# The residual sums behind two output products, moved from VectorE to GpSimd

## The chip, the cores and the metric

The kernel runs on one core of a Trainium2 chip. The metric is the time of one execution on the device in microseconds (us), here the median of three runs.

## What is computed

Two transformer blocks, one behind the other, on 512 tokens of width 1024 in float32, with 16 meta tokens in front (528 columns in the first mixer). What matters here is how a layer of the first block ends and how the next one begins:

```
def first_block(...):
    h = concatenate([meta, x])
    for layer in range(DEPTH):                  # 2: a gated delta rule mixer, then an attention
        hn = rmsnorm(h, pre_norm[layer])
        y = gdn_mixer(hn, ...) or mla_mixer(hn, ...)      # each ends in "... @ w_out"
        h = h + rmsnorm(y, post_norm[layer])    # the residual sum
    return h[:, N_META:]
```

The second block (a gated linear attention and a differential attention beside each other, then a feed-forward net) takes `h` and starts with `rmsnorm(x) * (1 + scale) + shift`.

## The kernel before

Features lie on the 128 partitions and tokens along the columns, so a layer's activations are KD = 8 tiles of 128 x 528 or 128 x 512. The residual `h` is the buffer `res` (`hT`, and `hx` for its 512 real tokens). `scr` is scratch memory, `hn_all` holds the output product (`yT`, `yq`), and `ring` holds four slots for weights. Every engine has a program written out by hand in which order and waits are fixed: a block for SyncE (L2114), TensorE (L2195), ScalarE (L2510) and VectorE (L2769). `s[...]` are semaphores; `up(name, n)` gives the semaphore and the count to wait for. GpSimd has no program of its own.

An output product is made by four helpers that both layers share, with n = "g" for the mixer and n = "m" for the attention:

- `gemm_out_pe` multiplies tile by tile into PSUM (L444, and for the attention L760 with its own loop).
- `gemm_out_act` copies each tile out (L480) and squares it (L483), and turns the mean of squares into a reciprocal root with Ln and Exp (L487, L488); each of the two needs a table load.
- `gemm_out_dve` adds up the squares (L495, L498), waits for the root, and then does for each of the eight tiles a scaling (L504: product x gain x root, into `gtmp`) and a residual sum (L514: `res` += `gtmp`). One scaling is issued ahead, so the order is scaling 0, scaling 1, sum 0, scaling 2, sum 1 and so on. Each sum counts up `gres` or `mres`.

In the mixer the residual was written to memory early, since the mixer uses its buffer, and is read back (L2190, semaphore `h_in`); the VectorE waits for that before the sums (L509).

What comes next waits for the sums one by one. Behind the mixer, ScalarE squares residual tile k (L852) when `gres` has reached k + 1, TensorE forms the mean of squares (L654), ScalarE makes the root (L854, L855), VectorE scales the residual (L956, L959), and TensorE starts on the projections (L663). Behind the attention it is the same with L1618 (waits for `mres`), L1297, L1620 to L1622, L1816 and, with a step on ScalarE between (L1627), L1326. There VectorE also does six small operations on the modulation (L1803 to L1808) and a memset (L1810) that waits for all eight sums, and SyncE waits for all eight before it loads the next weights (L1227, L1230).

Of the kernel before, what the change touches and what calls it, by code (L numbers as in the profile page):

```python
# [13 lines left out]
ALU = mybir.AluOpType  # L14
# [5 lines left out]
KD = D // P  # L20
SEQ = 512
N_META = 16
L = SEQ + N_META
# [173 lines left out]
def two_blocks(nc, t):  # L197

    ctx = ExitStack()
    with ctx:  # L200
        def sb(name, n):
            return ctx.enter_context(nc.sbuf_tensor(name, [P, n], F32))

        def sem(name):
            return ctx.enter_context(nc.semaphore(name))
# [3 lines left out]
        res = sb("res", KD * L)  # L209
# [16 lines left out]
        hT = res[:, :].rearrange("p (k n) -> p k n", k=KD)  # L226
# [9 lines left out]
        def col(name, k=0):  # L236
            at = VEC_ROWS[name][0] + k
            return COLS[:, at:at + 1]
# [119 lines left out]
        for i_ in range(QK_HEADS):  # L358
            for l_ in range(1, 7):
                for part_ in range(2):  # L360
                    SIDE += [(x, n_) for x, n_, _, b_ in beside(i_, l_, part_) if b_ == (KD if x in DENSE else 1)]
            SIDE += scan_side(i_)
# [31 lines left out]
        def gate_no(name, n):  # L394
# [11 lines left out]
            sg_d fo0 fo1 fo_mm xo_d xo_tr ob_d out_st go_t csil_z rev rr km_d h_out h_in""".split()  # L406
        s = {n: sem(n) for n in names}
        s.update({n: s[old] for n, (old, _) in REUSED.items()})

        def up(name, n):  # L410

            return s[name], n + REUSED.get(name, (None, 0))[1] + (name in CREDITED)
# [14 lines left out]
        block = ctx.enter_context(nc.Block())  # L427
# [46 lines left out]
        gtmp = scr[:, SCR_N - 8 * L:SCR_N].rearrange("p (k n) -> p k n", k=KD)  # L474
# [15 lines left out]
        def gemm_out_dve(dve, n, gain, y, h, width):  # L490
            acc_ = gacc[:, 0:width]
            for m in range(KD):
                dve.wait_ge(*up(n + "o_sq", m + 1))
                if m == 0:
                    ins = nc.vector.tensor_copy(acc_, gsqb[0][:, 0:width])  # L495
                else:
                    dve.wait_ge(*up(n + "o_acc", m))
                    ins = nc.vector.tensor_tensor(acc_, acc_, gsqb[m % 2][:, 0:width], ALU.add)  # L498
                ins.then_inc(s[n + "o_acc"], 1)
            dve.wait_ge(*up(n + "o_rstd", 1))  # L500
            dve.wait_ge(*up(n + "out_ev", KD))

            def scaled(m):
                nc.vector.scalar_tensor_tensor(out=gtmp[:, m, 0:width], in0=y[:, m, :], scalar=col(gain, m),  # L504
                                               in1=grs[:, 0:width], op0=ALU.mult, op1=ALU.mult).then_inc(s[n + "o_t"], 1)

            scaled(0)
            if n == "g":
                dve.wait_ge(*up("h_in", 16))  # L509
            for m in range(KD):  # L510
                if m + 1 < KD:
                    scaled(m + 1)
                dve.wait_ge(*up(n + "o_t", m + 1))
                nc.vector.tensor_tensor(h[:, m, :], h[:, m, :], gtmp[:, m, 0:width], ALU.add).then_inc(s[n + "res"], 1)  # L514


        hx = hT[:, :, N_META:L]
# [432 lines left out]
        def mla_dve(dve):  # L950
# [44 lines left out]
            for n in range(MLA_HEADS):  # L995
# [10 lines left out]
                dve.wait_ge(*up("pv", n + 1))  # L1006
                V.tensor_tensor(oq[:, n, :], PS[:, 6, :], zs_b[n % 2], ALU.mult).then_inc(s["ogm"], 1)
            gemm_out_dve(dve, "m", "post1", yq, hx, SEQ)


# [111 lines left out]
        for n_, (_, w_, kind_) in enumerate(IN_SLOTS):  # L1122
            for m_ in range(6 if kind_ in ("gv", "dv") else max(w_ // P, 1)):
                IN_TILES.append((n_, kind_, m_, seen.get(kind_, 0)))
                if kind_ not in ("gv", "dv"):
                    seen[kind_] = seen.get(kind_, 0) + 1
            if kind_ in ("gv", "dv"):
                seen[kind_] = seen.get(kind_, 0) + 1
# [1637 lines left out]
            b2_act(act)  # L2766


        @block.vector  # L2769
        def _(dve):  # L2770
            nonlocal dve_link
# [269 lines left out]
            out_scale(QK_HEADS - 1)  # L3041
            out_gate(QK_HEADS - 1)
            gemm_out_dve(dve, "g", "post0", yT, hT, L)
            mla_dve(dve)
            b2_dve(dve)
# [24 lines left out]
```

## Time and profile before

| | before |
|---|---|
| median of 3 runs | 2382.87 us (2379.72 to 2386.46) |
| the profiled execution, its own time | 2391.3 us |
| its span in the trace | 2389.5 us |
| TensorE busy | 2237.2 us, 94% |
| VectorE busy | 961.0 us, 40% |
| ScalarE busy | 745.3 us, 31% |
| GpSimd busy | 0.2 us, 4 instructions |

In the rows below PE is TensorE's matmul and PEld its weight load, DVE is VectorE, ACT is ScalarE, POOL is GpSimd and SPq the queue of SyncE. L504 is line 504 of the kernel. PEclk is the clock that TensorE was granted, as a share of full speed. A chain of waits is followed back from the last instruction, at each step to what released it. Busy times of TensorE are modelled, and spans on POOL are rough.

### The profile page before, as it was taken

Reading aid. Unit: us, or ns where it says so; the run is one execution under the profiler, and the core shown is the slowest. Engines: PE = TensorE matmul, PEld = TensorE weight load, DVE = VectorE, ACT = ScalarE, POOL = GpSimd, SP = SyncE. Lnnn points to the kernel's source line nnn. Section 1 sums busy time; section 2 is a strip of 40 time slices with the busy share of each in tenths; the row PEclk is TensorE's granted clock in tenths of the full one; section 3 lists DMA queues with packets and bytes.
Section 4 is the critical chain, followed back from the end, with each engine's and each line's share of the span. In section 5 each row is a group of like instructions: output and inputs, shape, how many; then the busy total and the mean of one; then the engine's idle time right before and its main releaser. Section 6 shows DMA issues by size and latency. Waiting matters only on the chain.

```text
span 2389.5 us, 42768 instructions
## 1 busy us (share of the span) xinstructions
PE 2237.2 (94%) x19095; PEld 1624.7 (68%) x19095; DVE 961.0 (40%) x1821; ACT 745.3 (31%) x1378; POOL 0.2 (0%) x4
## 2 busy tenths in 40 slices
PE   6799999999998898899999998989999898999999
PEld 5587877777777687555555544465576447888888
DVE  1554545445535301333333301664245525456532
ACT  4434343344343201334434302623434411000000
POOL 0000000000000000000000000000000000000000
PEclk9899999999999899999999999999999898999999
DMA  5123122222211232111112220311000213333230
GB/s 184 37 72 91 55 72 73 66 75 66 65 55 55 70 104 71 31 31 54 39 31 67 53 70 0 111 38 46 27 18 1 71 36 94 96 88 89 84 115 18
DMA packets 200624, 150.41 MB, mean 63 GB/s; under 512 B 16360, under 2 KB 198122, under 8 KB 200058
## 3 DMA queue, kind: packets, MB, share of 16 engines
q1 hardware_dynamic: 200442, 147.69, 20.8%
q8 instruction: 151, 2.47, 0.5%
q14 instruction: 31, 0.25, 0.0%
HBM read 143.41 MB, written 4.26 MB: 62 GB/s over the span
## 4 chain that ended last, share of the span: by engine, by line
PE 88%; DVE 6%; ACT 3%; issue 2%; DMA 1%; SPq 0%; DVEq 0%; ACTq 0%
PE PS L2268 14%; PE PS L1536 11%; PE PS L1564 6%; PE PS L444 5%; PE PS L698 5%; PE PS L760 5%; PE PS L1317 4%; PE PS L1326 3%; PE PS L1319 3%; PE PS L1496 2%; PE PS L704 2%; PE PS L821 2%; PE PS L741 2%; PE PS L742 2%; PE PS L2389 1%
## 5 line engine op out<-in xcount | busy, mean ns | idle before, releaser
L2268 PE MATMUL PS<-hn_all,ring 128*128 128x264 f32 x1536 | 414.1, 405 | 6.2 <-issue 5.1
L2268 PEld LDWEIGHTS PS<-hn_all,ring 128*128 128x128 f32 x1536 | 284.7, 196 | 56.0 <-issue 9.3
L444 PE MATMUL PS<-big,ring 128*128 128x264 f32 x512 | 117.1, 393 | 2.4 <-DMA ring<-in_gdn_w_out 2.4
L698 PE MATMUL PS<-hn_all,ring 128*128 128x512 f32 x256 | 115.0, 592 | 0.0
L444 PEld LDWEIGHTS PS<-big,ring 128*128 128x128 f32 x512 | 99.2, 194 | 20.3 <-issue 2.8
L760 PE MATMUL PS<-big,ring 128*128 128x512 f32 x256 | 111.2, 592 | 0.0
L1317 PE MATMUL PS<-ring,hn_all 128*128 128x256 f32 x384 | 96.1, 404 | 3.1 <-ACT scr L1762 2.5
L1536 PE MATMUL PS<-scr 128*128 128x256 f32 x352 | 85.0, 385 | 4.6 <-DVE scr L2027 4.6
L760 PEld LDWEIGHTS PS<-big,ring 128*128 128x128 f32 x256 | 48.2, 190 | 58.3 <-issue 57.7
L899 ACT ACTIVATE scr<-PS,scr 128x528 f32<-128x528 f32 (+1 forms) x64 | 34.6, 540 | 165.8 <-DVE scr L986 165.6
L1317 PEld LDWEIGHTS PS<-ring,hn_all 128*128 128x128 f32 x384 | 75.4, 202 | 15.8 <-issue 4.5
L1536 PE MATMUL PS<-hn_all,scr 128*128 128x256 f32 x352 | 83.6, 380 | 0.0
L698 PEld LDWEIGHTS PS<-hn_all,ring 128*128 128x128 f32 x256 | 47.5, 190 | 50.8 <-issue 46.4
L1326 PE MATMUL PS<-hn_all,ring 128*128 128x384 f32 (+1 forms) x224 | 72.3, 519 | 6.4 <-ACT hn_all L1627 5.3
L1536 PEld LDWEIGHTS PS<-scr 128*128 128x128 f32 x352 | 67.9, 193 | 14.7 <-DVE scr L2027 5.3
L498 DVE TENSOR_TENSOR scr<-scr 128x528 f32<-128x528 f32 (+1 forms) x14 | 9.8, 700 | 167.3 <-ACT scr L483 167.3
L1786 ACT ACTIVATE scr<-scr 128x512 f32<-128x512 f32 x22 | 13.8, 629 | 198.3 <-DVE scr L2047 198.3
L2815 DVE SCALAR_TENSOR_TENSOR scr<-scr,vecs 128x528 f32<-128x528 f32 x96 | 73.4, 765 | 2.3
L2579 ACT ACTIVATE scr<-PS,vecs 128x264 f32<-128x264 f32 x64 | 30.6, 477 | 140.0 <-PE PS L2268 139.9
L1319 PE MATMUL PS<-hn_all,ring 128*128 128x512 f32 x160 | 73.9, 608 | 0.0
L1536 PEld LDWEIGHTS PS<-hn_all,scr 128*128 128x128 f32 x352 | 67.3, 191 | 9.3
L480 ACT ACTIVATE hn_all<-PS 128x528 f32<-128x528 f32 (+1 forms) x16 | 9.7, 604 | 203.7 <-PE PS L444 108.9
(475 smaller groups left out, 3990.8 us busy)
## 6 DMA issues: line engine op xcount, KB each, us to landing
ring<-in_w_mod SPq DMA_DIRECT2D x24, 1024.0 KB, 5.4
ring<-in_gdn_w_in SPq DMA_DIRECT2D x16, 1024.0 KB, 5.5
ring<-in_w_in SPq DMA_DIRECT2D x12, 1024.0 KB, 5.5
hn_all<-in_w_ffn_in SPq DMA_DIRECT2D x22, 512.0 KB, 5.2
ring<-in_w_ffn_in SPq DMA_DIRECT2D x22, 512.0 KB, 5.3
ring<-in_mla_w_in SPq DMA_DIRECT2D x9, 1024.0 KB, 5.3
ring<-in_gdn_w_in SPq DMA_DIRECT2D x16, 512.0 KB, 5.2
ring<-in_gdn_w_out SPq DMA_DIRECT2D x8, 1024.0 KB, 6.6
```

Of the source, the lines that this page charges most:

```text
L444: ins = nc.tensor.matmul(PS[:, 2 * (m % 2) + h, 0:x.stop - x.start], wslot(m % 4, P, 16)[:, k, :], src[:, k, x], start=(k == 0), stop=(k = ...
L698: ins = mm(o, wz_pair(p)[:, k, j * P:(j + 1) * P], hq[:, k, :], start=(k == 0), stop=(k == KD - 1))
L704: ins = mm(o, wq_pair(p)[:, j, k, c:c + P], cq[:, k, :], start=(k == 0), stop=(k == 1))
L741: mm(scores(q)[:, a_:b_], qn_b[j][:, x], kn_b[j][:, a_:b_], start=True, stop=False)
L760: ins = mm(PS[:, MOUT[m % 2], :], wslot(m % 4, P, 16)[:, k, :], oq[:, k, :], start=(k == 0), stop=(k == 15))
L1317: ins = mm(PS[:, b, 0:256], xm[:, k, m * P:(m + 1) * P], w[:, k, :], **f)
L1319: ins = mm(PS[:, b, :], w[:, k, m * P:(m + 1) * P], xm[:, k, CTX:TOK2], **f)
L1326: ins = mm(PS[a:a + rows, b + h, 0:TOK2 // 2], w[:, k, m * rows:(m + 1) * rows], xm[:, k, h * TOK2 // 2:(h + 1) * TOK2 // 2], **f)
L1536: ins = mm(f_bank(u, q), a[:, k, :], b[:, k, :], start=(k == 0), stop=(k == 3))
L1564: ins = mm(PS[:, q, 0:QTR], a[:, k, :], b[:, k, :], start=(k == 0), stop=(k == KH - 1))
L2268: ins = mm(o, wslot(slot_, 256)[:, k, m * P:(m + 1) * P], hn[:, k, b * HALF:(b + 1) * HALF], start=(k == 0), stop=(k == KD - 1))
L2815: ins = V.scalar_tensor_tensor(out=acc[c % 2], in0=pre[c % 2][:, j:j + L], scalar=CONV[:, j, tile:tile + 1], in1=acc[c % 2], op0=ALU.mult, ...
```

## The change

The scalings stay on VectorE, now eight in a row. The sums, with their waits, go to a new program for GpSimd: for the mixer a wait for the read-back residual, then for each tile a wait for its scaling and the sum; behind it the same for the attention. What waits for the sums waits for the same counts of the same semaphores.

```
@@ gemm_out_dve
-            scaled(0)
+            for m in range(KD):
+                scaled(m)
+
+        def residual_pool(pool, n, h, width):
             if n == "g":
-                dve.wait_ge(*up("h_in", 16))
+                pool.wait_ge(*up("h_in", 16))
             for m in range(KD):
-                if m + 1 < KD:
-                    scaled(m + 1)
-                dve.wait_ge(*up(n + "o_t", m + 1))
-                nc.vector.tensor_tensor(h[:, m, :], h[:, m, :], gtmp[:, m, 0:width], ALU.add).then_inc(s[n + "res"], 1)
+                pool.wait_ge(*up(n + "o_t", m + 1))
+                nc.gpsimd.tensor_tensor(h[:, m, :], h[:, m, :], gtmp[:, m, 0:width], ALU.add).then_inc(s[n + "res"], 1)
...
+        @block.gpsimd
+        def _(pool):
+            residual_pool(pool, "g", hT, L)
+            residual_pool(pool, "m", hx, SEQ)
```

VectorE behind the mixer's output product, before (`go_t` counts scalings, `go_rstd` is the root, `mrstd` the root of the next norm):

```order
L498 TENSOR_TENSOR scr<-scr 128x528 [waits go_acc,go_sq] x7
L504 SCALAR_TENSOR_TENSOR scr<-hn_all,vecs,scr 128x528 [waits gout_ev,go_rstd]
L504 SCALAR_TENSOR_TENSOR scr<-hn_all,vecs,scr 128x528 [waits h_in]
L514 TENSOR_TENSOR res<-res,scr 128x528 [waits go_t]
L504 SCALAR_TENSOR_TENSOR scr<-hn_all,vecs,scr 128x528
L514 TENSOR_TENSOR res<-res,scr 128x528 [waits go_t] x2
L956 SCALAR_TENSOR_TENSOR scr<-res,vecs,scr 128x528 [waits mrstd]
```

The pair of a scaling and a sum in the middle stands there five more times. The same place on VectorE in the changed program, whose line numbers are one higher from here on:

```order
L498 TENSOR_TENSOR scr<-scr 128x528 [waits go_acc,go_sq] x7
L504 SCALAR_TENSOR_TENSOR scr<-hn_all,vecs,scr 128x528 [waits gout_ev,go_rstd]
L504 SCALAR_TENSOR_TENSOR scr<-hn_all,vecs,scr 128x528 x7
L957 SCALAR_TENSOR_TENSOR scr<-res,vecs,scr 128x528 [waits mrstd]
L957 SCALAR_TENSOR_TENSOR scr<-res,vecs,scr 128x528 x7
```

The sums and the wait for `h_in` are gone from it. GpSimd in the changed program, from its last start-up memset to its end:

```order
L3068 MEMSET const-uint8-127 128x1
L2770 UNCONDITIONAL_BRANCH [waits barrier_Pool_Activation_PE_DVE_SP_gather]
L515 ISA
L515 TENSOR_TENSOR res<-res,scr 128x528 [waits go_t,h_in]
L515 TENSOR_TENSOR res<-res,scr 128x528 [waits go_t] x7
L515 TENSOR_TENSOR res<-res,scr 128x512 [waits go_t] x8
```

Before, it ended with the memset. Now all sixteen sums stand there, and an ISA instruction ahead of them and of their first wait.

## Rows read from the trace of the kernel before

**Rows 1.** The page: busy times, and the chain that ended last by engine.
```profile
PE 2237.2 (94%) x19095; PEld 1624.7 (68%) x19095; DVE 961.0 (40%) x1821; ACT 745.3 (31%) x1378; POOL 0.2 (0%) x4
PE 88%; DVE 6%; ACT 3%; issue 2%; DMA 1%; SPq 0%; DVEq 0%; ACTq 0%
```

**Rows 2.** Chain of waits behind the mixer: start us, us, what.
```profile
949.71 1.45 DVE scr L504 x2
951.16 0.62 DVE res L514
951.78 0.68 DVE scr L504
...
958.95 0.63 DVE res L514
...
959.60 0.65 ACT scr L852
...
960.30 2.06 PE PS L654 x8
...
962.39 0.70 ACT scr L854
...
963.10 1.28 ACT L855
```

**Rows 3.** Chain of waits behind the attention.
```profile
1488.38 1.41 DVE scr L504 x2
1489.80 0.60 DVE res L514
1490.40 0.66 DVE scr L504
```

**Rows 4.** Windows: us, PE, PEld, DVE, ACT, POOL busy (count), PEclk, DMA, GB/s.
```profile
949.71:960.18 10.47, 7.51 (x24) 5.40 (x24) 10.47 (x16) 4.44 (x7) 0.00 (x0) 0.72 0.30 95
1488.38:1498.60 10.22, 7.45 (x12) 2.82 (x12) 10.22 (x17) 4.36 (x7) 0.00 (x0) 0.68 0.00 0
```

**Rows 5.** ScalarE's squares: busy us, mean ns | idle before, releaser; min/median/max ns.
```profile
L852 ACT ACTIVATE scr<-res 128x528 f32<-128x528 f32 x8 | 5.1, 644 | 6.1 <-DVE res L514 6.1
...
L1618 ACT ACTIVATE scr<-res x8: 629/630/632, 1490.4 to 1498.6; 128x512 f32<-128x512 f32 x8
```

**Rows 6.** Timeline of TensorE: start us, us, what, count [idle before].
```profile
952.51 9.84 PE L654 MATMUL PS<-scr,CT 128*128 128x264 f32 x32 [5.52 <-ACT scr L852]
```

**Rows 7.** VectorE's groups by line in both places: count | busy us, mean ns.
```profile
L504 DVE SCALAR_TENSOR_TENSOR scr<-hn_all,vecs,scr 128x528 f32<-128x528 f32 x8 | 6.1, 768 | 3.9 <-ACT scr L488 3.9
L514 DVE TENSOR_TENSOR res<-res,scr 128x528 f32<-128x528 f32 x8 | 5.6, 706 | 0.0
...
L504 DVE SCALAR_TENSOR_TENSOR scr<-hn_all,vecs,scr 128x512 f32<-128x512 f32 x8 | 5.9, 750 | 4.3 <-ACT scr L488 4.3
L514 DVE TENSOR_TENSOR res<-res,scr 128x512 f32<-128x512 f32 x8 | 5.4, 691 | 0.0
```

**Rows 8.** Timeline of GpSimd: the last of its four instructions.
```profile
0.33 0.10 POOL L3061 MEMSET const-uint8-127<- 128x1 uint8 x1
```

**Rows 9.** Windows of 2 us in the first place, columns as in group 4.
```profile
952.00:954.00 2.00, 1.49 (x4) 1.19 (x5) 2.00 (x4) 1.10 (x2) 0.00 (x0) 0.50 0.39 125
...
956.00:958.00 2.00, 2.00 (x10) 1.54 (x9) 2.00 (x4) 0.99 (x2) 0.00 (x0) 1.00 0.00 0
```

**Rows 10.** Reload of the residual: its issue in the timeline, and its landing.
```profile
887.43 1.15 SPq L2190 DMA_DIRECT2D res<-h_spill  x1
...
res<-h_spill SPq DMA_DIRECT2D x1, 2112.0 KB, 11.8
```

**Rows 11.** Timeline of the SyncE queue behind the attention.
```profile
1498.67 3.43 SPq L1230 DMA_DIRECT2D ring<-in_w_in  x4
```

**Rows 12.** Timeline of VectorE: the last two sums of each place.
```profile
958.86 1.32 DVE L514 TENSOR_TENSOR res<-res,scr 128x528 f32<-128x528 f32 x2
...
1497.29 1.30 DVE L514 TENSOR_TENSOR res<-res,scr 128x512 f32<-128x512 f32 x2
```

## The prediction

> **What bounds the kernel now.** I read the page first. TensorE is busy for 94% of the span and makes up 88% of the chain that ended last, while VectorE is 6% of it and GpSimd has four instructions in all [rows 1]. So VectorE being less loaded is worth nothing by itself: the change can only act where VectorE stands on the chain. Next I read the chain of waits around the two places that are edited. Both are on it. In the first, from 949.71 us, the chain goes through two scalings and then turn by turn through a residual sum (0.62) and a scaling (0.68), up to the sum at 958.95, before ScalarE and TensorE get it back [rows 2]; in the second, from 1488.38 us, it does the same with 0.60 and 0.66 [rows 3]. The window tables say the same: over 949.71 to 960.18 and over 1488.38 to 1498.60 VectorE is busy the whole time [rows 4]. These two stretches, 10.5 and 10.2 us, are all that the change can move. 0.3% of this kernel, 7.1 us, is about what a measurement can tell from no change.
>
> Why is VectorE on the chain there, with TensorE doing something beside it? Each residual tile is squared by ScalarE (0.64 us) as soon as it is summed, and the square goes to TensorE, which forms the mean for the next norm. The squares wait for the sums seven times, 6.1 us in all [rows 5], and TensorE's 32 matmul records take 9.84 us from 952.51, a little less than VectorE's burst [rows 6]. **TensorE is the close second**: if sums came much faster, it would take over.
>
> **The change, part by part.**
> (a) *Eight sums per place leave VectorE.* They are 8 x 706 ns and 8 x 691 ns by duration, and overlap the next instruction a little, so that a scaling and a sum together advance by 0.68 + 0.62 = 1.30 us in the first place and 0.66 + 0.60 = 1.26 in the second [rows 2, 3, 7]. Scalings alone can follow each other: the first two take 1.45 us together [rows 2], which is 0.68 + 0.77. All eight would end after 7 x 0.68 + 0.77 = 5.53 us in the first place and 7 x 0.66 + 0.75 = 5.37 in the second.
> (b) *Eight sums per place come to GpSimd.* The trace has nothing of the kind: GpSimd did four memsets of 128x1 at 0.1 us in the first microsecond [rows 8]. Lower bound: VectorE's own 0.70 for the same operands [rows 7]. Upper bound: ScalarE streams one operand of this size in 0.64 [rows 5]; an engine that takes two operands one behind the other needs 2 x 0.64 = **1.28 us** (2 x 0.63 = 1.26 at 512 columns). I take the upper end. An engine that was given no work in this kernel is unlikely to keep pace with VectorE. The Trainium skill (GPSIMD Engine Reference, Elementwise) gives 4497 ns for such an add of 2048 columns against VectorE's 2293, from which I estimate 1.16 us at 528 columns; no row here shows it.
> (c) *Do the two engines run at the same time?* The scaling reads two tiles of this memory (the product and the root) and the sum reads two others. If each instruction runs without the other being slowed, the sums of the first place end at 0.77 + 0.03 + 8 x 1.28 = 11.04 us after its start, against 960.18 - 949.71 = 10.47 before. If they exclude each other, they end after 5.53 + 8 x 1.28 = 15.77 us, in whichever order they take turns, because then only the sum of the work counts. Nothing in this profile has GpSimd and VectorE work side by side, so no row chooses; the two totals are the ends, and I take the exclusive one as the likelier. The Trainium skill speaks against this change: SBUF — State Buffer, Who interferes with whom, says that a VectorE instruction with two SBUF inputs contends with a GpSimd instruction that reads SBUF, and that the later one blocks fully. By it the second total holds, without it the first.
> (d) *The tail behind the last sum.* Now the last sum ends at 960.18 [rows 12] and ScalarE's Ln starts at 962.39, 2.21 later, because ScalarE's seventh square and TensorE's last two tiles (2.06 for x8) are still in line [rows 2]. With sums spaced wider than a square and a tile of matmuls (half of 2.06, 1.03), nothing is in line: the square (0.65) and the table load (1.28) stay, 1.96 with the gaps, so 0.25 us comes back per place. If TensorE is at its lower level then, the last tile takes 2.06 instead of 1.03 and costs up to 0.5 more instead. The granted clock was 0.50 (1.2 GHz) from 952 to 954 and 1.00 (2.4 GHz) from 956 [rows 9], after the engine had been without work for 5.5 us [rows 6]; I count it as risen by the end of the burst in the changed kernel too, and keep the 0.5 for the range. What follows (Ln, Exp, next scaling, projections starting at the low level) is only shifted.
> (e) *Waits.* GpSimd's first sum waits for the reload of the residual from memory, issued at 887.43 and on its way 11.8 us, so there since about 899 [rows 10]: nothing. Behind GpSimd's waits nothing else is queued. VectorE reaches its next wait earlier and gains nothing from it: in the first place that is the root of the following norm; in the second, six small operations of the modulation get done beside the sums instead of behind them, and the memset behind them waits for the eighth sum anyway. The SyncE queue waits for that sum too and issues the next four weight loads from 1498.67 [rows 11]; they move with the sum, as does the work that needs them. Nothing for all of these.
>
> **The sum.** First place: 15.77 - 10.47 = +5.30, less 0.25 = +5.05. Second place: 5.37 + 8 x 1.26 = 15.45 against 1498.59 - 1488.38 = 10.21 [rows 12], +5.24, less 0.2 = +5.0. Together **+10.1 us**. The profiled execution took 2391.3 us with a span of 2389.5; it would go to 2401.4. It lies 8.4 us above the median of the three runs, 2382.9, and the terms are differences of the same size in either, so the forecast for the median is 2382.9 + 10.1 = **2393.0 us**, slower by 0.42%. By the skill's 1.16 us the sums would be 8 x 0.12 and 8 x 0.13 shorter, and the result 2391.0.
>
> **The rivals.**
> *They run side by side* (it would end on the other side: not slower). Place: the same 16 sums. The first sum then ends at 949.71 + 0.80 + 1.28 = 951.79, where it ended before (951.78), and the last 0.57 later; less the tail, +0.3 and +0.45, together +0.75: 2383.6. At the lower bound of 0.70 us a sum, sums would be ready as fast as scalings, the first 0.57 earlier, but TensorE's 9.84 us [rows 6] then bound the place, so the gain stops at 0.57 + 0.5: 2381.8. This decides as soon as a sum can start while a scaling streams. For it: the edit exists to overlap them, and the tiles are different. Against: two engines, four input streams from one memory. Even in the exclusive case, sums under about (3.55 + 0.25 + 10.47 - 5.53) / 8 = 1.09 us would keep the total under the 7.1 us that can be told.
> *Half of it.* The engines slow each other for part of each instruction. Halving the 5.4 us of scalings that count gives +10.1 - 5.4 = +4.7: 2387.6.
> *The sums are dearer still*, by a fixed cost per instruction on an engine that is told what to do by more than a datapath. Three passes of ScalarE's row, 1.92 us, give 0.80 + 15.4 = 16.2 side by side (+5.5 a place, 2393.9) and 5.53 + 15.4 = 20.9 exclusive (+10.2 a place, 2403). The order of the changed program also has an ISA instruction ahead of the first sum and its wait. If that or the first sum's code is loaded only when the sum is released, the first place pays once: the nearest row of a load is ScalarE's table load, 1.28 us [rows 2]. The skill (GPSIMD Engine Reference, Instruction dispatch) tells of about 6 us at the first call of a freshly loaded routine; on top of my sum that would be 2399. With 949 us of idle time ahead of the first sum I count it as done by then.
>
> **How the numbers follow.** Exclusive 0.55, side by side 0.25, half 0.10, dearer 0.10. The predicted time is that of the exclusive case. The range goes down to the side-by-side case at its cheaper end, less about one us for the scatter of the runs (2381), and up to the exclusive case with a cold last tile at both places (+1.5), a late first sum, or part of the dearer case (2399). That leaves out less than 2 in 10. The likeliest case alone reaches from 2391, by its cheaper sums, to 2395. Slower by over 0.3%: nine tenths of the exclusive case and all of the dearer one, 0.60. Faster by over 0.3% would take a gain of 7.1 us where TensorE allows 1.1; 0.03 is left for scatter. The rest, 0.37, is no change.
>
> **What would show it.** Right: sums of 1.1 to 1.3 us on GpSimd, starts of neighbouring sums about 1.97 us apart while scalings run, or scalings first and sums in a block behind; the last sum ending some 15.8 and 15.5 us behind the first scaling; squares waiting for GpSimd; the rest of the program shifted and equal. Side by side: sums back to back from the end of the first scaling, scalings still 0.77 each, last sum after 11 us. Dearer: sums above 1.5 us even after the last scaling. My forecast is wrong if the stretches from the first scaling to the last sum stay under 13 us, or if time moves anywhere outside of them.

## The result, and the profile after

| | before | after |
|---|---|---|
| median of 6 runs each | 2382.70 us (2379.72 to 2386.46) | 2393.31 us (2387.66 to 2399.01) |
| ratio of the runs | | 1.0044, 95% interval 1.0026 to 1.0062 |
| the profiled execution, its own time | 2391.3 us | 2387.66 us |
| its span | 2389.5 us | 2385.8 us |

The changed kernel is slower by 10.6 us in these runs, 6.2 to 14.8 by the interval. Twelve further runs of the same kernel (first experiment) put it at 1.0029. The two profiled executions cannot be set against each other as wholes: the one of before was among the slowest of its kernel and the one of after the fastest of its six. I compare them place by place.

The page after, busy times and the chain by engine, as in [rows 1]:

```profile
PE 2230.8 (94%) x19095; PEld 1622.0 (68%) x19095; DVE 965.6 (40%) x1805; ACT 745.7 (31%) x1378; POOL 26.5 (1%) x20
PE 87%; DVE 5%; ACT 3%; issue 2%; POOL 1%; DMA 1%; SPq 0%; POOLq 0%; DVEq 0%; ACTq 0%
```

VectorE lost sixteen sums of 0.7 us and yet is busy for 4.6 us more. GpSimd's 26.3 us of sums are new. The chain of waits behind the mixer after (start us, us, what), which answers to [rows 2]:

```profile
946.12 0.78 DVE scr L504
...
947.04 13.29 POOL res L515 x8
960.33 0.02 issue
960.35 0.64 ACT scr L853
...
961.01 1.28 ACT L855
...
962.31 0.70 ACT scr L855
```

The alternation of scaling and sum has become one block of eight sums on GpSimd. The place takes 960.33 - 946.12 = 14.21 us to its last sum, against 10.47 before [rows 4]. Behind the attention it is the same, against [rows 3]:

```profile
1488.35 0.76 DVE scr L504
...
1489.18 11.74 POOL res L515 x7
1500.92 1.25 POOLq L200
...
1504.13 0.69 ACT scr L1621
```

The start of Ln there before, from the chain:

```profile
1500.73 0.69 ACT scr L1620
```

There the last sum ends at 1502.17 (its share stands in the row of the queue, the last of the block): 13.82 us, against 10.21. From the first scaling to the start of Ln, with the tail in it, the first place went from 12.68 to 16.19 us (962.31 - 946.12) and the second from 12.35 to 15.78: **+3.5 and +3.4, +6.9 us together**.

How the two engines share the place shows in short pieces of the timeline after (start us, us, engine line, what, count), which answer to [rows 7]:

```profile
947.49 3.52 DVE L504 SCALAR_TENSOR_TENSOR scr<-hn_all,vecs,scr 128x528 f32<-128x528 f32 x2
949.21 3.52 DVE L504 SCALAR_TENSOR_TENSOR scr<-hn_all,vecs,scr 128x528 f32<-128x528 f32 x2
950.93 3.52 DVE L504 SCALAR_TENSOR_TENSOR scr<-hn_all,vecs,scr 128x528 f32<-128x528 f32 x2
...
948.68 3.48 POOL L515 TENSOR_TENSOR res<-res,scr 128x528 f32<-128x528 f32 x2
950.41 5.20 POOL L515 TENSOR_TENSOR res<-res,scr 128x528 f32<-128x528 f32 x3
...
959.02 1.30 POOL L515 TENSOR_TENSOR res<-res,scr 128x528 f32<-128x528 f32 x1
```

Scalings start 1.72 us apart (947.49, 949.21, 950.93) where they could follow each other every 0.68, and sums start 1.73 apart (948.68, 950.41). Both engines move in step: one scaling and one sum per 1.72 us. The last sum, with no scaling beside it, takes 1.30.

### The profile page after: what moved, and what is told of

It is laid out like the page before. It is cut to its first block, busy times and chain, and to the rows that moved or that the text cites. A ratio compares the mean times of both kernels' runs of the same rounds, so it can differ in the third digit from the quotient of the medians.

```text
span 2385.8 us, 42771 instructions
## 1 busy us (share of the span) xinstructions
PE 2230.8 (94%) x19095; PEld 1622.0 (68%) x19095; DVE 965.6 (40%) x1805; ACT 745.7 (31%) x1378; POOL 26.5 (1%) x20
## 4 chain that ended last, share of the span: by engine, by line
PE 87%; DVE 5%; ACT 3%; issue 2%; POOL 1%; DMA 1%; SPq 0%; POOLq 0%; DVEq 0%; ACTq 0%
PE PS L2269 14%; PE PS L1537 11%; PE PS L1565 6%; PE PS L444 5%; PE PS L699 5%; PE PS L761 5%; PE PS L1318 3%; PE PS L1327 3%; PE PS L1320 3%; PE PS L1497 2%; PE PS L705 2%; PE PS L822 2%; PE PS L742 2%; PE PS L743 2%; PE PS L2390 1%
## 5 line engine op out<-in xcount | busy, mean ns | idle before, releaser
L1318 PEld LDWEIGHTS PS<-ring,hn_all 128*128 128x128 f32 x384 | 72.8, 195 | 14.8 <-issue 4.8
```

Of the source, the lines that this page charges most:

```text
L1318: ins = mm(PS[:, b, 0:256], xm[:, k, m * P:(m + 1) * P], w[:, k, :], **f)
```

## The experiments

Every kernel was run in five rounds beside the kernel before, on one chip for each group of four. The time of the kernel before scatters from 2374.6 to 2393.3 us over both groups (medians 2382.24 and 2382.94), so an interval is some 3 us to either side, and the length of the two places in the profiles is the sharper measure.

**The changed kernel again.** No edit.

> The changed kernel once more, unedited. From its profile the two places grew by 3.7 and 3.6 us and gave 0.2 us each back in the tail, +6.9 in all, while the medians differ by 10.6. Theory A (only the two places cost time): +7 us against the kernel before, ratio 1.003. Theory B (something outside of them costs 3 to 4 us more): +10 us or more again, ratio 1.0044 or above. In the profile both expect sums of 1.71 us beside scalings and 1.28 us alone.

Median 2389.55 us of 12 runs, ratio 1.0029 (1.0015 to 1.0042): +6.9 us, 3.6 to 10.0. The places are the same to 0.02 us: chain and timeline of this run read

```profile
947.33 0.78 DVE scr L504
...
948.25 13.30 POOL res L515 x8
...
963.53 0.70 ACT scr L855
```

963.53 - 947.33 = 16.20. The runs agree with the 6.9 us of the places, and the interval of the first measurement holds 6.9 too. Theory B's 10 us lies at the very edge of this interval; theory A is the better of the two here.

**One place only, twice.** VectorE keeps scalings and sums behind the attention, in the old order:

```
+            if n == "m":
+                scaled(0)
+                for m in range(KD):
+                    ...
+                    nc.vector.tensor_tensor(h[:, m, :], h[:, m, :], gtmp[:, m, 0:width], ALU.add).then_inc(s[n + "res"], 1)
+                return
             for m in range(KD):
                 scaled(m)
...
-            residual_pool(pool, "m", hx, SEQ)
```

> Sums on GpSimd behind the mixer only; behind the attention they are on VectorE in the old order. Theory A: +3.5 us against before, all of it in the first place. Theory B (a cost outside the places that comes with a GpSimd program as such): +3.5 plus the same 3 to 4 us as the full change, +7.

2390.37 us, ratio 1.0032 (1.0020 to 1.0045): +7.6 us, 4.8 to 10.7, more than theory A expected, and for theory B. The profile did not bear that out: its GpSimd took the block it took before, and nothing in the second place:

```profile
952.58 13.29 POOL L523 TENSOR_TENSOR res<-res,scr 128x528 f32<-128x528 f32 x8 [952.14 <-DVE scr L504]
```

So I ran it again.

> The sums on GpSimd behind the mixer only, a second time. The profile of the first run has the first place 3.7 us longer and everything behind it equal to before, yet the median was +7.6 us (4.8 to 10.7). Theory A (the places alone; what differs outside is how often TensorE is at its lower clock, by chance): about +3.5 us now, and over both runs an interval that comes near it. Theory B (a GpSimd program as such costs some us): +7 again.

2388.92 us, ratio 1.0021 (1.0005 to 1.0037): +5.0 us, 1.2 to 8.8. This interval holds both the 3.5 of theory A and the 7 of theory B, so the repeat doesn't decide. The two runs together come to about +6.3 us, some 4.5 to 8.5, and that leaves 3.5 out: taken by the medians alone, the expectation for both runs was missed. I then turned it round: the sums on GpSimd behind the attention only.

> The sums on GpSimd behind the attention only; behind the mixer they are on VectorE in the old order. Theory A: second place 13.8 us instead of 10.2, +3.4 in all. Theory B: +7, as for the first place alone and for both.

2385.44 us, ratio 1.0016 (1.0004 to 1.0028): +3.8 us, 1.0 to 6.7, as theory A has it, and a GpSimd program with eight sums is there as well. Its block is the one of the full change:

```profile
1488.40 12.97 POOL L524 TENSOR_TENSOR res<-res,scr 128x512 f32<-128x512 f32 x8 [1487.95 <-DVE scr L504]
```

This interval leaves 7 out: a GpSimd program as such doesn't cost 3 to 4 us. In the trace of the first one-place kernel, what runs behind the first place is as long as before, and its other 2 us lie ahead of it (first scaling at 951.66 instead of 949.71). Why the medians of the first place are too high is taken up under the scatter below.

**The root left in PSUM.** ScalarE writes the reciprocal root back to its PSUM bank, and the scaling reads one tile of SBUF instead of two:

```
-            nc.scalar.activation(grs, grs, ACT.Exp, scale=-0.5).then_inc(s[n + "o_rstd"], 1)
+            nc.scalar.activation(bank(4), shape(grs), ACT.Exp, scale=-0.5).then_inc(s[n + "o_rstd"], 1)
...
-                                               in1=grs[:, 0:width], op0=ALU.mult, op1=ALU.mult).then_inc(s[n + "o_t"], 1)
+                                               in1=root, op0=ALU.mult, op1=ALU.mult).then_inc(s[n + "o_t"], 1)
```

`root` is `halves(4)` in the mixer and `PS[:, 4, 0:SEQ]` in the attention. In the mixer the other two operands are written as two halves as well; in the attention the operand in PSUM is the only difference in the scaling.

> As changed, but ScalarE writes the reciprocal root to the PSUM bank it came from, and the scaling takes it from there, so that a scaling reads one tile of SBUF instead of two. Theory C (a scaling with two SBUF inputs and a sum on GpSimd get in each other's way): sums 1.28 us each from the first to the last, scalings about 0.8 us each, places 0.8 + 8 x 1.28 = 11.1 and 10.8 us instead of 14.2 and 13.8, and the kernel within 1 to 2 us of the one before. Theory D (a sum takes 1.7 us when it waits for its own scaling, or any VectorE work beside it slows it): sums stay at 1.7 us, +7 us.

2383.06 us, ratio 1.0000 (0.9985 to 1.0016): the loss can no longer be told. Timeline of VectorE and GpSimd, and the chain, of this run:

```profile
942.26 5.49 DVE L506 SCALAR_TENSOR_TENSOR scr<-hn_all,vecs,PS 128x528 f32<-128x528 f32 x8 [3.91 <-ACT PS L488]
...
943.18 10.14 POOL L517 TENSOR_TENSOR res<-res,scr 128x528 f32<-128x528 f32 x8 [942.74 <-DVE scr L506]
...
955.31 0.70 ACT scr L857
```

Eight scalings in 5.49 us instead of 11.78, eight sums in 10.14 instead of 13.28, and they overlap fully. The place ends its last sum after 953.33 - 942.26 = 11.07 us, where the forecast's side-by-side case had 11.04, and Ln starts at +13.05, 0.37 later than before; the second place is 0.31 later (1494.30 - 1481.64 = 12.66 against 12.35). The second place, where nothing else about the scaling differs, ends its last sum after 10.68 us instead of 13.82. One operand decides: theory C holds and D is out.

Its control is the kernel before with the same two edits, all sums on VectorE.

> The kernel before (all sums on VectorE, old order) with the root left in PSUM: the control for the run with the root in PSUM and sums on GpSimd. If the PSUM operand alone neither costs nor gives anything, places of 10.5 and 10.2 us and no change of the time; then all that the other run gained against the changed kernel is contention taken away.

2382.10 us, ratio 0.9999 (0.9984 to 1.0013), scalings of 0.758 us by duration against 0.768 [rows 7]:

```profile
L506 DVE SCALAR_TENSOR_TENSOR scr<-hn_all,vecs,PS 128x528 f32<-128x528 f32 x8 | 6.0, 758 | 3.9 <-ACT PS L488 3.9
```

From the first scaling to Ln its first place takes 955.99 - 943.36 = 12.63 us, against 12.68. The PSUM operand by itself changes next to nothing, so what it gave in the other kernel is contention taken away.

**Sums behind all scalings.** GpSimd waits for the eighth scaling before its first sum, so nothing overlaps:

```
             for m in range(KD):
-                pool.wait_ge(*up(n + "o_t", m + 1))
+                pool.wait_ge(*up(n + "o_t", KD))
```

> As changed, but GpSimd waits for all eight scalings before its first sum, so that nothing overlaps. Scalings 0.69 us apart (5.5 us in the first place), then eight sums of 1.28 us: 15.8 and 15.5 us per place instead of 14.2 and 13.8. Theory C with partial overlap: 1.6 us more per place than the change, +10 us against before. If the engines excluded each other fully, as forecast, it would cost the same as the change.

2394.69 us of 6 runs, ratio 1.0051 (1.0031 to 1.0071): +12.1 us, 7.4 to 16.9. The chain and the GpSimd group of this run:

```profile
946.45 5.53 DVE scr L504 x8
...
952.12 10.12 POOL res L515 x8
...
L515 POOL TENSOR_TENSOR res<-res,scr x16: 1258/1288/1319, 952.1 to 1502.8; 128x528 f32<-128x528 f32 x8, 128x512 f32<-128x512 f32 x8
```

5.53 + 10.12 with 0.14 between: the last sum after 15.79 us, the forecast's 15.77. This is the exclusive case, built as an experiment, and its first place is 1.6 us longer than the changed kernel's; full exclusion would have left them equal. The expected +10 us lies in the interval. A sum with no scaling beside it has a median of 1.288 us over both widths.

**Sums split between the engines.** The root in PSUM; GpSimd sums tiles 0, 2, 4, 6 and VectorE 1, 3, 5, 7, each with its own count, and ScalarE waits for the one that belongs to its tile:

```
+            for m in range(1, KD):
+                scaled(m)
+                at = m - 1 if m < KD - 1 else m
+                if m % 2 == 0 or m == KD - 1:
+                    ...
+                    nc.vector.tensor_tensor(h[:, at, :], h[:, at, :], gtmp[:, at, 0:width], ALU.add).then_inc(s[n + "res"], 1)
...
+            for m in range(0, KD, 2):
```

> Root in PSUM; GpSimd sums the even tiles, VectorE the odd ones, with a count of its own for each. Theory C: the sums of VectorE have two SBUF inputs and contend with those of GpSimd, the scalings do not. VectorE has 8 x 0.69 + 4 x 0.62 = 8.0 us of work per place, and four of its sums may each be held up to 0.9 us: places of 8.0 to 11.6 us. TensorE's matmuls of the squares (9.84 us from 952.51 before) bound the first place from below, so the gain against before is at most about 0.5 us a place, too little to measure.

2384.44 us, ratio 1.0004 (0.9990 to 1.0017): nothing to be told from no change. The timelines of GpSimd and TensorE, and Ln from the chain:

```profile
952.78 1.71 POOL L528 TENSOR_TENSOR res<-res,scr 128x528 f32<-128x528 f32 x1 [0.26 <-DVE scr L506]
...
954.03 1.02 DVE L517 TENSOR_TENSOR res<-res,scr 128x528 f32<-128x528 f32 x1
...
949.54 10.37 PE L668 MATMUL PS<-scr,CT 128*128 128x264 f32 x32 [5.65 <-ACT scr L866]
...
959.95 0.70 ACT scr L868
```

The sums are done 8.45 us after the first scaling (955.05 - 946.60), two us sooner than before, and Ln starts at +13.35, 0.67 later than before, where up to 0.5 us of gain was expected. TensorE, the close second of the prediction, took the place over: its matmuls start 2.94 us behind the first scaling (before: 2.80), run without a gap for 10.37 us, and end just ahead of Ln. Its granted clock was 0.50 (1.2 GHz) from 949 to 955 and 1.00 (2.4 GHz) from 957. The sums in which both engines read two tiles contend again: GpSimd's last takes 1.71, and VectorE's last 1.02 instead of 0.70.

**The scatter.** Outside the places the profiled executions differ by some us, up and down. One stretch in which they do, 1580 to 1640 us, in windows of before and then of after (us, PE, PEld, DVE, ACT, POOL busy, PEclk, DMA, GB/s):

```profile
1580.00:1640.00 60.00, 53.30 (x1222) 40.57 (x1222) 38.11 (x61) 17.54 (x26) 0.00 (x0) 0.94 0.13 38
```
```profile
1580.00:1640.00 60.00, 53.84 (x1264) 41.85 (x1264) 41.26 (x65) 18.42 (x28) 0.00 (x0) 1.00 0.13 38
```

The granted clock was 0.94 of full in one and 1.00 in the other, and more matmuls fell into the stretch at the higher. The other kernels show either picture there, and so does one kernel in two executions: 0.94 in the first run of the one-place kernel, 1.00 in its repeat. It goes with the whole stretch behind the second place. From its Ln to the end of the span it takes 888.8 us before, 888.8 in the first one-place run and 888.5 in the kernel with the second place only, but 881.7 and 881.8 in the two profiles of the changed kernel and 881.8 in the repeat of the one-place kernel. These 7 us are as much as the whole change costs. What selects one or the other I did not try.

The clock also goes with most of what the medians add to the places. Each execution has its mean granted clock on record. Over the 64 of the kernel before in the two groups, the span falls by 1.7 us for every 0.001 of clock (correlation -0.85). The two runs of the one-place kernel had on average 0.9679 and 0.9687, against 0.9705 and 0.9704 for the kernel before beside them. I estimate from this, at equal clock, +3.1 and +2.2 us for the first place, +3.9 for the second, and +5.9 and +5.8 for both (first measurement and repeat), each to some 2 us. The estimates for kernels with a longer first place come out a little low, since TensorE waits in it at the lower clock (0.77 over 943 to 965 us, against 0.84 before). At equal clock, +7 for one place is thus out, and the +10.6 of the first measurement has no cost outside the places behind it. Why these runs were granted less clock stays open.

## Why the prediction was right, and where it was off

It said 2393.0 us, 2381 to 2399, and slower. The median was 2393.3, then 2389.6 on the repeat; direction and range hold. The closeness of the first number is luck: by the places the change costs 6.9 us, not 10.1, and the other 3 us go, by the estimate above, with the lower clock of those six runs (0.9680 on average, against 0.9705). The case that the number was built on, full exclusion (chance 0.55), is not what happened. What happened lies nearer to "half of it", which had a chance of 0.10.

- *Where it acts.* Right. Both places stand on the chain, and they are where the traces show the change to cost time.
- *Price of a sum.* Forecast 1.28 us at 528 columns, from two passes of ScalarE. Measured alone 1.26 from start to start and 1.30 by duration. That two passes of ScalarE are the reason is not shown; the size came out. The estimate of 1.16 from the figure of the Trainium skill (GPSIMD Engine Reference, Elementwise) was 8% low.
- *Overlap.* This is the term that was mis-sized: "If they exclude each other, they end after 5.53 + 8 x 1.28 = 15.77 us." The engines contend, but the pair is cheaper than its parts. Together a scaling and a sum need 1.72 us, where back to back they need 1.26 + 0.68 = 1.94. Some 0.22 us of each of seven scalings stays hidden, 1.6 us a place: 15.8 - 1.6 = 14.2, as measured. The kernel with sums behind all scalings shows the 15.8 that I had forecast. The rule of the Trainium skill that I weighed (SBUF — State Buffer, Who interferes with whom) is borne out in its main point, contention of a VectorE instruction with two SBUF inputs, by the PSUM experiment. It calls the contention an exclusive lock; taken over whole instructions, that would be the 1.94 us, and 1.72 were measured. Whether the 0.22 us are parts of an instruction in which it doesn't read, so that the reading itself is exclusive, no run here shows.
- *Tail.* Forecast 0.25 and 0.2 us back. Measured 962.31 - 960.33 = 1.98 against 2.21, and 1504.13 - 1502.17 = 1.96 against 2.14. TensorE's granted clock was 1.00 from 956 us in the first place and from 1498 in the second, before the end of the burst, as assumed.
- *Waits.* Right for `h_in`: the first sum starts 0.14 us behind the end of the first scaling (947.04 - 946.90), where the forecast had 0.03. None of the 6 us that the prediction weighed for loading GpSimd's code is seen there; a set-up stands at the program's start:

```profile
L515 POOLq MODIFY_POOL_CONFIG  x2: 11/11/11, 0.7 to 0.8; - x2
```

- *Small operations.* "Done beside the sums instead of behind them" was half right, see below; it cost nothing.
- *Rivals.* Side by side would have been true with one operand less in SBUF, and its 11.04 us was measured as 11.07. "Half of it" (+4.7, 2387.6) had the mechanism of what happened, but hid too much: not half of the scalings' time goes on beside the sums, but 1.6 of 5.5 us a place. "Dearer" did not occur: the last sum, with no scaling beside it, took 1.30 us.

Of the signs that I named, "the stretches from the first scaling to the last sum stay under 13 us" did not occur (14.2 and 13.8), and "about 1.97 us apart" was 1.72. The last sums ended 14.2 and 13.8 us behind the first scaling, not 15.8 and 15.5. "If time moves anywhere outside of them" did occur in the profiles, by up to 7 us, but it follows the granted clock and not the change: the repeat of the one-place kernel has it and its first run doesn't.

## What to carry to other kernels

Moving half of an elementwise pair from VectorE to GpSimd does not halve the burst when both read two tiles of SBUF: here the pair went from 1.30 us per tile on one engine to 1.72 on two. Before such a move, count the SBUF inputs of what VectorE runs at that time; taking one of them from PSUM freed both engines. Freed, the move still gained nothing, since a sum on GpSimd takes 1.26 us and the whole pair on VectorE 1.30. And look for the close second: with the sums two us faster, TensorE's matmuls at the lower clock held the place where it was.

## What the runs showed that I had not expected

Small operations of VectorE are held up by GpSimd's sums as well, some with a single input tile (L1805 and L1806) among them. Behind the attention, in the kernel before, in the changed kernel and then in the one with sums behind all scalings (timeline; L1804 before is L1805 after):

```profile
1498.79 0.18 DVE L1804 TENSOR_SCALAR modx<-mod 128x16 f32<-128x16 f32 x1
```
```profile
1499.72 1.32 DVE L1804 TENSOR_TENSOR mod<-mod,vecs 128x96 f32<-128x96 f32 x1
1501.07 1.13 DVE L1805 TENSOR_SCALAR modx<-mod 128x16 f32<-128x16 f32 x1
1502.23 0.17 DVE L1806 TENSOR_SCALAR modx<-mod 128x8 f32<-128x8 f32 x1
```
```profile
1494.32 1.18 DVE L1805 TENSOR_SCALAR modx<-mod 128x16 f32<-128x16 f32 x1
1495.53 1.18 DVE L1806 TENSOR_SCALAR modx<-mod 128x8 f32<-128x8 f32 x1
1496.74 1.21 DVE L1807 TENSOR_TENSOR modx<-modx,vecs 128x16 f32<-128x16 f32 x1
```

L1806 takes 0.17 us with GpSimd idle, from 1502.23 on, and 1.18 beside a sum. It works on 8 columns, so what it takes is a wait, about as long as a sum of 512 columns, 1.23 from start to start. Not every small operation waits: the two behind L1807 took 0.15 and 0.14 us while the sums went on. The Trainium skill (SBUF — State Buffer, Who interferes with whom) counts `tensor_scalar` among the operations whose two-port modes use the pair of ports shared with GpSimd; these rows agree, but no run here varies the mode. Such a wait of over one us for eight columns would hurt on a chain; here the memset behind them waits for the eighth sum anyway.
